# Two-block mixer: the last quarter of the next weights fetched before piece 2, and two weight sums formed before piece 1

### What is the reference?

```python
hn = rms_norm(h, norm_w)
proj = hn @ w_in
u_f, g_f, q, k, v, g_a = jnp.split(proj, SPLIT_POINTS, axis=-1)
...
for c, (window, dilation) in enumerate(DILATED_CONFIGS):
    o_c, lse_c = dilated_window_attention(q[:, :, sl], k[:, :, sl], v[:, :, sl], window, dilation, slopes)
alpha = jax.nn.softmax(jnp.stack(lses, axis=0), axis=0)
o = jnp.sum(alpha[..., None] * jnp.stack(outs, axis=0), axis=0).reshape(B, S, ATTN_WIDTH)
y_a = o * jax.nn.silu(g_a)
mixed = jnp.concatenate([y_f, y_a], axis=-1) @ w_out
h = h + mixed
```

### What was edited?

`make` is split after its second sum into `make_first` and `make_last`. In pairs 1 to 3, after the first projection, GpSimd now combines piece 0, forms two sums, combines piece 1, forms the other two sums and goes on with pieces 2 and 3; before, it combined pieces 0 and 1 and then formed all four sums. The Sync queue issues the load of quarter 3 before the fetch of piece 2 and the store of piece 0 instead of behind them. Everywhere else the two halves of `make` follow each other as before.

```diff
-    def make(self, nc, pool, n):
+    def make_first(self, nc, pool, n):
         done = 14 * (n - 1) + self.STEPS
         raw, mixed = self.raw, self.mixed
...
         nc.gpsimd.tensor_tensor(mixed[:, 1], raw[:, 3], mixed[:, 0], ALU.subtract).then_inc(self.made, 1)
+
+    def make_last(self, nc, pool, n):
+        done = 14 * (n - 1) + self.STEPS
+        raw, mixed = self.raw, self.mixed
         need(pool, self.prod, done + 5)
         nc.gpsimd.tensor_tensor(mixed[:, 2], raw[:, 3], raw[:, 1], ALU.subtract).then_inc(self.made, 1)
...
                         load(n + 1, 2)
                         fetch_bias(g)
+                        load(n + 1, 3)
                         late.fetch_piece(sp, t, g - 1, 2)
                         late.keep_piece(sp, t, g - 1, 0)
-                        load(n + 1, 3)
                         late.fetch_piece(sp, t, g - 1, 3)
...
-                seven.make(nc, pool, 0)
+                seven.make_first(nc, pool, 0)
+                seven.make_last(nc, pool, 0)
...
                                 late.combine(nc, pool, g - 1, 0)
-                                late.combine(nc, pool, g - 1, 1)
...
-                    seven.make(nc, pool, n + 1)
+                    seven.make_first(nc, pool, n + 1)
+                    if mixing and p == 0:
+                        late.combine(nc, pool, g - 1, 1)
+                    seven.make_last(nc, pool, n + 1)
                     if mixing and p == 0:
                         late.combine(nc, pool, g - 1, 2)
                         late.combine(nc, pool, g - 1, 3)
```

### Where does the old version spend its time?

How to read it: one execution, slowest core, us unless ns; L and a number is a source line. 1 busy time by engine, 2 the same in 40 slices (tenths; PEclk the granted TensorE clock), 3 DMA queues, 4 the chain that set the end, 5 groups by cost and what they waited for, 6 DMA issues and landing times. The chain is left out here.

```text
span 3504.9 us, 43834 instructions
## 1 busy us (share of the span) xinstructions
PE 3353.2 (96%) x16395; PEld 1818.3 (52%) x16395; DVE 1284.6 (37%) x2780; ACT 1017.1 (29%) x2411; POOL 918.6 (26%) x705
## 2 busy tenths in 40 slices
PE   8999999998999999998999999999999999889999
PEld 4485858583545445443544554445454545444444
DVE  3344352534424434444323432333243324423422
ACT  4313131331414323332323422442243224110100
POOL 1002020206253352534211241124112321421132
PEclk9999999999999999999999999999999999999999
DMA  7101010113021123221167154725372726331421
GB/s 229 28 20 36 20 37 13 32 59 84 17 51 28 37 46 134 90 96 48 31 34 49 44 90 37 49 56 75 40 46 58 75 44 38 87 117 53 192 96 60
DMA packets 284381, 217.11 MB, mean 62 GB/s; under 512 B 124604, under 2 KB 249932, under 8 KB 278752
## 3 DMA queue, kind: packets, MB, share of 16 engines
q1 hardware_dynamic: 281068, 214.30, 31.4%
q10 hardware_dynamic: 3104, 0.01, 0.1%
HBM read 168.47 MB, written 45.81 MB: 61 GB/s over the span
## 5 line engine op out<-in xcount | busy, mean ns | idle before, releaser
L2406 PE MATMUL d<-hT,w_tiles 128*128 128x512 f32 x1280 | 579.4, 596 | 5.2 <-DMA w_tiles<-in_w_in 5.2
L2406 PE MATMUL d<-w_room,w_tiles 128*128 128x512 f32 x960 | 440.8, 602 | 17.3 <-POOL w_tiles L2356 17.3
L2406 PEld LDWEIGHTS d<-hT,w_tiles 128*128 128x128 f32 x1280 | 242.4, 191 | 303.9 <-issue 296.8
L549 PE MATMUL m<-hT,w 128*128 128x512 f32 x704 | 321.1, 593 | 1.3 <-ACT pre L699 1.3
L2406 PEld LDWEIGHTS d<-w_room,w_tiles 128*128 128x128 f32 x960 | 182.8, 193 | 243.4 <-issue 220.9
L2443 POOL TENSOR_TENSOR w_z<-w_u,w_y 128x512 f32<-128x512 f32 x40 | 50.7, 1268 | 814.5 <-ACT w_y L2412 814.5
L1364 PE MATMUL n<-hT,wo 128*128 128x512 f32 x512 | 226.5, 597 | 4.8 <-DMA wo<-in_w_in 4.8
L549 PEld LDWEIGHTS m<-hT,w 128*128 128x128 f32 x704 | 124.9, 191 | 116.0 <-issue 115.8
L1364 PE MATMUL n<-mix_na,wo 128*128 128x512 f32 x384 | 169.4, 594 | 0.9 <-POOL wo L1264 0.9
L3056 ACT ACTIVATE mix_f<-sneg,negmax 128x192 f32<-128x192 f32 (+1 forms) x384 | 161.0, 426 | 5.6 <-DVE negmax L3170 5.6
L1364 PEld LDWEIGHTS n<-hT,wo 128*128 128x128 f32 x512 | 96.7, 191 | 125.6 <-issue 120.0
(11 more groups left out here) (389 smaller groups left out, 5230.3 us busy)
## 6 DMA issues: line engine op xcount, KB each, us to landing
w_tiles<-in_w_in SPq DMA_DIRECT2D x96, 256.0 KB, 3.1
trig<-in_trig SPq DMA_DIRECT2D x16, 1024.0 KB, 4.9
mix_f<-alpha SPq DMA_DIRECT2D x64, 192.0 KB, 6.4
ada<-in_w_ada SPq DMA_DIRECT2D x8, 1024.0 KB, 11.5
xg<-in_x SPq DMA_DIRECT2D x4, 2048.0 KB, 16.2
w<-in_w_in SPq DMA_DIRECT2D x16, 512.0 KB, 3.9
rb<-r_rows SPq DMA_DIRECT2D x16, 512.0 KB, 4.9
wo<-in_w_in SPq DMA_DIRECT2D x32, 256.0 KB, 3.4
```

The costliest lines, as they stand in the source:

```text
L549: last = nc.tensor.matmul(bank[n % 2][:], w[:, k], hT[:, k, (n % 4) * TB:(n % 4 + 1) * TB], start=(k == 0), stop=(k == KC - 1))
L2406: last = nc.tensor.matmul(bank[self.bank_of(n, j, i)][:], w[:, k], x[k], start=(k == 0), stop=(k == h - 1))
```

### How long did it take before?

| | before |
|---|---|
| median of 3 runs | 3505.95 us (3505.53 to 3507.4) |
| profiled execution | 3506.91 us, its span 3504.9 us |
| TensorE matmul busy | 3353.2 us (96%) |
| TensorE weight loads busy | 1818.3 us (52%) |
| VectorE busy | 1284.6 us (37%) |
| ScalarE busy | 1017.1 us (29%) |
| GpSimd busy | 918.6 us (26%) |
| mean granted TensorE clock | 0.986 of full speed |
| L2406, products with sums of rows: idle before them, ended by GpSimd's L2356 | 17.3 us |
| a load of a weight quarter (256 KB), issue to landing, median | 3.1 us |

### What was predicted before the run?

TensorE was taken to bound the dilated stage; its idle times and slow restarts in three head pairs, 4.97 + 2.41 + 5.74 + 2.78 + 5.02 + 1.64 = 22.6 us, were to go, giving 3483.4 us, range 3480 to 3490.

### Did it help?

The kernel needs nearly the same time, 0.42% less.

| | before | after |
|---|---|---|
| median | 3505.95 us (5 runs, 3505.16 to 3508.03) | 3491.45 us (5 runs, 3490.26 to 3493.36) |
| ratio to before | 1 | 0.9958, 95% interval 0.9943 to 0.9972 |
| span of the profiled execution | 3504.9 us | 3491.6 us |
| L2406 (L2412 after), products with sums of rows: busy; idle ended by GpSimd | 440.8; 17.3 us | 433.9; 1.8 us |
| mean granted TensorE clock | 0.986 | 0.987 |

The change makes the kernel faster by 14.5 us; 22.6 us were forecast, and the time lies 1.45 us above the stated range.

What follows compares the result with a forecast made beforehand.

Steps and rivals of the forecast that it cites:

- The stop it removes: TensorE's idle times of 4.97, 5.74 and 5.02 us before the second product of the value columns go in three head pairs.
- The slow restart as part of the gain: That second product, after the stop, loses its 2.41, 2.78 and 1.64 us above the 3.60 us at full clock.
- The size of this term: Idle and slow restart at the second product of the value columns both go in three head pairs: 22.6 us.
- Nothing is given back: Clearing of the probabilities ends near 2061, the first exponential wants it near 2065, so no gain is lost there.
- 4 us of slack: Between the end of clearing the probabilities, near 2061, and the first exponential's need of it, near 2065.
- The rival: Theory B, for the missing 10 us: GpSimd has too much to do before the clearing; stores moved, 3490 to 3492 us.

### Why was the prediction wrong in its size and right in its direction?

The change puts the load of the last weight quarter before the fetch of piece 2 in the Sync queue, and lets GpSimd form two of four weight sums before it combines piece 1 of the outputs of the pair of heads before (there are eight pieces, and three pairs have them). The prediction was 3483.4 us from 3505.95; measured were 3491.45 us, ratio 0.9958 (0.9943 to 0.9972).

- **The stop it removes: right.** TensorE had stood 4.97, 5.74 and 5.02 us at the second product of the value projection, in the three pairs that combine pieces. All three stops are gone; the second sum ends at 2011.15 us and the product starts, without a wait, at 2013.87.
- **The slow restart as part of the gain: right.** The first product after the stop took 6.01, 6.38 and 5.24 us at a clock granted at 0.64 of full speed on average from 2022 to 2028 us, and takes 3.60 now. The Trainium skill, page "TensorE: Matmul & The Clock Gate", Part 1, says that this clock gate is either at 1.2 or at 2.4 GHz, never between; the traces agree: 0.50 from 2061 to 2064 us in the changed kernel and 1.00 in the stretches without a stop, with means between for stretches that hold both.
- **The size of this term: right.** The forecast was 7.38, 8.52 and 6.66 us per pair. With the two stores of values also moved forward in the Sync queue, which takes away the loss described next, the three pairs became shorter by 7.60, 8.68 and 6.84 us, in sum 23.1 us.
- **"Nothing is given back": wrong; this is the step that failed.** The prediction put the loss at nothing, because it saw 4 us of slack at the end of the pair's second projection. The changed kernel gained only 4.99, 3.61 and 4.21 us in the stretches of the trace around the three stops, 12.8 us in sum (outside them the profiled execution is 0.5 us shorter). 10.3 us went at the end of the same projection, where TensorE's idle time before the attention scores rose from 0.90 us to 2.06, 4.56 and 2.09 us (6.0 us in sum) and the first instructions behind it ran slowly: from the first to the third group of scores it took 5.37, 5.36 and 5.37 us instead of 3.94 (the remaining 4.3 us), with a granted clock of 0.50 from 2061 to 2064 us in pair 1.
- **Where the slack was counted wrongly.** GpSimd makes two additions there, the joins, with piece 7 between them, and then clears the tile of probabilities. The prediction took the clearing, wanted by the first exponential, as GpSimd's only deadline. An earlier one stands in front of it: the second join releases VectorE's last addition, and the scores start only after that. This addition was due when the last product ended, at 2058.7 us, and began at 2059.92. By itself the earlier deadline would have been met: with the stores issued earlier, the second join ended at 2058.73 us and the last product at 2059.30. What made it fail is the term that the prediction left out, the first join's wait for two stores. The join overwrites the buffer z and reads the buffer y, into which ScalarE first copies a product, so the store of z and the store of y must both have landed. Both stand in the Sync queue behind the fetch of piece 7, which waits until piece 5 is combined. In pair 1 the last product ended 10.2 us earlier than before and the store of z was issued only 4.8 us earlier; GpSimd waited 4.50, 6.22 and 3.72 us before the first join of the three pairs.
- **The slow landing is not new.** The store of z took 7.0, 8.1 and 6.5 us to land in the three pairs, and 5.9, 7.2 and 8.0 us in the kernel before, where the median of the sixteen stores of that line is 2.6 us in both. The Trainium skill, page "DMA: Bandwidth & Descriptors", section "Issuing engines are not separate DMA queues", says that transfers share 16 engines and interleave whoever starts them. The trace fits this: in pair 1 of the changed kernel the store was issued 3.3 us behind the first fetch of a piece, the fetches of alpha have a median of 6.4 us to landing, and the DMA engines were busy for 0.71 of the time from 2046 to 2053 us; that the fetches are the reason for the slow landing was not isolated.
- **The main cause, shown.** The loss of 10.3 us, which makes 12.8 us out of 23.1, is a chain of two orders fixed in the program: the stores behind piece 7's fetch, and piece 7 between the two joins. With the stores ahead of that fetch the kernel took 3486.0 us, ratio 0.9941 (0.9926 to 0.9956); with the second join ahead of piece 7 it took 3482.98 us, ratio 0.9932 (0.9917 to 0.9947). In both, the idle time before the scores was 0.90 us again in all three pairs, and in the profiled execution 10.3 us came back over the three. The medians came down by 5.5 and 8.5 us, their executions differ by up to 7.5 us, and the first interval overlaps with the changed kernel's, so the size of the loss rests on the traces. Which of the two stores held the join was not separated: the join waited for the store of z, but it also began 0.16 to 0.17 us after ScalarE's copy into y had ended, as in the kernel before. The rival, that GpSimd has too much work for the time left, fell: its work was the same in both and it fitted.
- **Which part of the change did it.** The early load alone, with pieces 0 and 1 still ahead of all sums, took 3491.95 us, ratio 0.996 (0.9946 to 0.9974): the whole measured gain. The split of the sums alone took 3506.17 us, ratio 0.9999 (0.999 to 1.0009): nothing. With the load early, the split removes the last 2.37 us of each stop, and the same time is lost again at the scores. Its worth appears only once that chain is cut: 23.1 us over the three pairs with the split, the early load and the stores moved, against 13.6 with the early load alone, in which the scores already began after 0.90 us.

### What carries over to other kernels?

When a stop of the bounding engine is removed, every later deadline in the same stretch moves forward by the stop and its slow restart; look for the nearest one that depends on an engine or a queue that does not move with it, not only for the one that seems to matter. On an in-order queue, follow a buffer to whoever reads it last: a store that waits behind a fetch it has nothing to do with can hold the next writer. A part of a change can be worth nothing alone, and nothing on top of another part, until a third order is put right; so time the parts alone and together.

### What did the runs show of the hardware that was not expected?

- The same idle time of TensorE can leave the clock alone or bring it down. With only the load moved, three stops of 2.37 us each were followed by products of 3.70, 5.40 and 3.70 us, where 3.60 is full speed; the granted clock over them was 1.00, 0.67 and 1.00. After the 0.90 us of idle time at the start of the scores no slow instruction followed in any of the kernels; after 2.06 us in the changed kernel the clock was 0.50 from 2061 to 2064 us, while in the kernel with only the split, 2.10 us before the scores of pair 2 left the next transposes at their full speed of 1.23 us.
- The landing of a store of 256 KB depends on where it stands: the stores of z behind a piece's fetches took 5.9 to 8.1 us in the kernel before and the changed one, against a median of 2.6 us over the sixteen stores of that line.
